# An eight-core encoder layer kernel: the first input transfers reordered and capped in number, constants moved to another queue, an early one-column activation

**Profiler page.** How to read it: one execution, slowest core, us unless ns; L and a number is a source line. 1 busy time by engine, 2 the same in 40 slices (tenths; PEclk the granted TensorE clock), 3 DMA queues, 4 the chain that set the end, 5 groups by cost and what they waited for, 6 DMA issues and landing times.

```text
span 1144.3 us, 18479 instructions; the slowest of 8 cores (1140.6 to 1144.3 us)
## 1 busy us (share of the span) xinstructions
PE 1082.0 (95%) x5745; PEld 530.3 (46%) x5854; DVE 580.2 (51%) x1005; ACT 544.2 (48%) x980; POOL 39.6 (3%) x56
## 2 busy tenths in 40 slices
PE   3898988989798999999999999999999999999998
PEld 1354456666443544444444444444444444444443
DVE  3567957776555644444444465435251616070707
ACT  3788778888688422222222245342425151606060
POOL 0000000000122000000000000000000000000000
PEclk9999999999998999999999999999999999999999
DMA  9935521341290571112220640040404040404007
GB/s 290 231 137 194 177 73 34 60 96 33 61 226 10 127 132 31 21 24 37 38 38 0 197 98 1 1 74 1 74 1 74 1 74 1 75 0 74 1 1 294
DMA packets 28140, 89.01 MB, mean 78 GB/s; under 512 B 2576, under 2 KB 14992, under 8 KB 21648
## 3 DMA queue, kind: packets, MB, share of 16 engines
q0 software_dynamic: 7072, 36.96, 18.3%
q1 hardware_dynamic: 20976, 50.86, 13.8%
HBM read 110.10 MB, written 12.58 MB: 107 GB/s over the span
## 4 chain that ended last, share of the span: by engine, by line
PE 82%; ACT 6%; issue 5%; DVE 4%; DMA 3%; ACTq 0%; SPq 0%; POOL 0%; DVEq 0%; POOLq 0%
PE ps L725 19%; PE ps L737 19%; PE ps L661 14%; PE ps L675 5%; PE ps L702 5%; PE ps L494 4%; DMA arena<-w_qkv 3%; PE ps L512 2%; PE ps L672 2%; PE ps L474 2%; PE ps L525 2%; DVE arena L944 1%; PE ps L467 1%; PE ps L542 1%; ACT arena L846 1%
## 5 line engine op out<-in xcount | busy, mean ns | idle before, releaser
L1138 DVE TENSOR_TENSOR arena<-ps,arena 128x512 f32<-128x512 f32 x256 | 176.9, 692 | 255.7 <-PE ps L737 220.6
L725 PE MATMUL ps<-arena 128*128 128x512 bf16 x1004 | 221.6, 379 | 1.1
L737 PE MATMUL ps<-arena 128*128 128x512 bf16 x1003 | 221.2, 379 | 1.1
L917 ACT ACTIVATE arena<-ps 128x512 f32<-128x512 f32 x128 | 76.3, 596 | 242.5 <-PE ps L725 241.8
L661 PE MATMUL ps<-arena 128*128 128x512 bf16 x752 | 179.9, 379 | 0.8
L725 PEld LDWEIGHTS ps<-arena 128*128 128x128 bf16 x1024 | 100.4, 98 | 120.7
L737 PEld LDWEIGHTS ps<-arena 128*128 128x128 bf16 x1024 | 100.0, 98 | 121.0
L883 ACT ACTIVATE arena<-ps,vec 128x512 f32<-128x512 f32 x96 | 66.0, 687 | 179.5 <-PE ps L661 179.5
L1103 DVE TENSOR_TENSOR arena<-arena,ps 128x512 f32<-128x512 f32 x96 | 66.0, 688 | 130.8 <-PE ps L675 94.0
L661 PEld LDWEIGHTS ps<-arena 128*128 128x128 bf16 x768 | 75.1, 98 | 90.4
L828 ACT ACTIVATE arena<-ps 128x512 bf16<-128x512 f32 (+1 forms) x184 | 86.1, 554 | 7.3 <-PE ps L512 6.9
(11 more groups left out here) (110 smaller groups left out, 960.2 us busy)
## 6 DMA issues: line engine op xcount, KB each, us to landing
arena<-xT SPq DMA_DIRECT2D x23, 1024.0 KB, 7.3
arena<-w_ff POOLq DMA_DIRECT2D x16, 1024.0 KB, 12.7
arena<-w_gate POOLq DMA_DIRECT2D x8, 1024.0 KB, 9.8
y<-arena SPq DMA_DIRECT2D x15, 512.0 KB, 2.7
arena<-w_qkv SPq DMA_DIRECT2D x6, 1024.0 KB, 14.4
xscratch<-arena SPq DMA_DIRECT2D x64, 64.0 KB, 2.0
arena<-xscratch SPq DMA_DIRECT2D x2, 2048.0 KB, 21.7
arena<-nabias POOLq DMA_DIRECT2D x4, 832.0 KB, 7.9
```

Of the source, the lines that this page charges most:

```text
L725: ins = e.matmul(ff_bank(g)[:], lhsT=w1s[s][:, k, fc * 128:(fc + 1) * 128], rhs=h2T[:, k, tb * 512:(tb + 1) * 512], start=(k == 0), stop=( ...
L737: ins = e.matmul(ff_bank(g)[:], lhsT=w2s[s][:, fc, d * 128:(d + 1) * 128], rhs=aTs[s][:, fc, tb * 512:(tb + 1) * 512], start=(fc == 0), st ...
L917: e.activation(out=t, in_=ff_bank(48 * grp + i)[:], func=AF.Relu).then_inc(a_rl, 1)
L1138: e.tensor_tensor(out=x1[tb][:, d, :], in0=ff_bank(g)[:], in1=x1[tb][:, d, :], op=ALU.add).then_inc(v_f2, 1)
```

**Timings so far.**

- time, median of 3: 1146.79 us
- profiled execution, its time: 1145.79 us
- its span on the slowest core (core 2): 1144.3 us
- spans of the eight cores: 1140.6 to 1144.3 us
- PE busy: 1082.0 us (95%)
- DVE busy: 580.2 us (51%)
- ACT busy: 544.2 us (48%)
- PE busy in 0 to 10, 10 to 20, 20 to 30, 30 to 40 us: 0.00, 5.36, 5.29, 9.56 us
- DMA in 10 to 20, 20 to 30, 30 to 40 us: 336, 349, 299 GB/s

**Computes.**

```
h = rmsnorm(x, norm1_g)                       # x: (4, 4096, 1024) float32
z = h @ w_in                                  # columns: NA q, k, v (512 each), Fourier input 512,
                                              #   memory q 512, three gates of 1024
gates = sigmoid(z[..., 2560:] + b_gate)
y_na  = neighbourhood_attention_2d(rmsnorm(q), rmsnorm(k), v, na_rpb) @ w_na_o
y_f   = fourier_mix(u) @ w_f                  # real part of a 2-D DFT over (positions, channels)
y_mem = memory_cross_attention(rmsnorm(qm), rmsnorm(mem_k), mem_v) @ w_mem_o
x = x + (g0 * y_na + g1 * y_f + g2 * y_mem) @ w_out
x = x + relu(rmsnorm(x, norm2_g) @ w_ff1)^2 @ w_ff2
```

**Modification.** The order of the first transfers and the waits between them are new; the two small tensors of constants are asked for by ScalarE; ScalarE then squares one column, which needs only a memset of VectorE. Block 1's sums, roots and scaling stand after item 0 and not after item 1, and the cast of the third weight after item 5 and not after item 3. The bytes moved and the rest of the arithmetic are the same.

```diff
-SUMS_AFTER = {1: 1, 7: 2, 10: 3, ...}
+SUMS_AFTER = {0: 1, 7: 2, 10: 3, ...}
-CAST_AFTER = {1: 1, 3: 2}
+CAST_AFTER = {1: 1, 5: 2}
...
         def sync_prog(e):
-            e.dma_start(out=cst[:], in_=cst_d).then_inc(d_cst, 16)
-            e.dma_start(out=vec[:], in_=vecs_d).then_inc(d_cst, 16)
             e.dma_start(out=xb[0][:, 0:1024], in_=xt_d[0][:, 0:1024]).then_inc(d_xa, 16)
             e.dma_start(out=xb[0][:, 1024:2048], in_=xt_d[0][:, 1024:2048]).then_inc(d_x[0], 16)
-            load_w(0)
-            for n in range(1, NBLK):
-                if n >= 3:
-                    e.wait_ge(v_h, 8 * (n - 2))
-                src = memt_d if n == MEM_BLK else xt_d[h_block(n)]
-                e.dma_start(out=xb[n % 3], in_=src).then_inc(d_x[n % 3], 16)
-                if n == 1:
-                    load_w(1)
-                elif n == 2:
-                    e.wait_ge(v_cw, 1)
-                    e.wait_ge(a_cw, 1)
-                    load_w(2)
+            load_wa(0)
+            load_wb(0)
+            e.wait_ge(d_x[0], 16)
+            load_block(1)
+            e.wait_ge(d_wa[WORDER[0][0]], 16)
+            load_wa(1)
+            e.wait_ge(d_wb[WORDER[0][0]], 16)
+            load_wb(1)
+            e.wait_ge(d_x[1], 16)
+            e.wait_ge(v_cw, 1)
+            e.wait_ge(a_cw, 1)
+            load_wa(2)
+            e.wait_ge(d_wa[WORDER[1][0]], 16)
+            load_wb(2)
+            e.wait_ge(d_wb[WORDER[1][0]], 16)
+            load_block(2)
+            e.wait_ge(d_wa[WORDER[2][0]], 16)
+            for n in range(3, NBLK):
+                e.wait_ge(v_h, 8 * (n - 2))
+                load_block(n)
...
         scalar_prog, ahead of token_squares(0):
+            e.dma_start(out=cst[:], in_=cst_d).then_inc(d_cst, 16)
+            e.dma_start(out=vec[:], in_=vecs_d).then_inc(d_cst, 16)
+            e.wait_ge(v_one, 1)
+            e.activation(out=vec2[:, 3:4], in_=vec2[:, 2:3], func=AF.Square).then_inc(a_warm, 1)
...
         vector_prog:
+            e.memset(vec2[:, 2:3], 1.0).then_inc(v_one, 1)
             e.memset(Va[:, :, :, 64:65], 1.0).then_inc(v_one, 1)
```

More of the change, by code:

```diff
@@ L62 @@
 LAST_Q = ITEMS.index(("q", 3, 3))
-SUMS_AFTER = {1: 1, 7: 2, 10: 3, 15: 4, 17: 5, 21: 6, 24: 7, 27: 8, 30: 9, 33: 10, 36: 11, 39: 12, 42: 13, 45: 14, 48: 15, 51: 16}
+SUMS_AFTER = {0: 1, 7: 2, 10: 3, 15: 4, 17: 5, 21: 6, 24: 7, 27: 8, 30: 9, 33: 10, 36: 11, 39: 12, 42: 13, 45: 14, 48: 15, 51: 16}
 SQ_AFTER = {5: 2, 8: 3, 10: 4, **{i: n + 1 for i, n in SUMS_AFTER.items() if 4 <= n < NBLK - 1}}
-CAST_AFTER = {1: 1, 3: 2}
+CAST_AFTER = {1: 1, 5: 2}
 WU_AFTER, QZ_AFTER = (36, 43), 56
@@ L238, in build @@
         d_wkv, d_wu = sem("d_wkv"), sem("d_wu")
+        a_warm = sem("a_warm")
         v_vec2, v_one = sem("v_vec2"), sem("v_one")
@@ L296, in sync_prog, with load_wa, load_wb, load_block @@
         def sync_prog(e):
-            e.dma_start(out=cst[:], in_=cst_d).then_inc(d_cst, 16)
-            e.dma_start(out=vec[:], in_=vecs_d).then_inc(d_cst, 16)
+            def load_wa(n):
+                wi, stage = WORDER[n]
+                e.dma_start(out=wst[stage][:, 0:4, :], in_=wqkv_d[wi][:, 0:4, :]).then_inc(d_wa[wi], 16)
+            def load_wb(n):
+                wi, stage = WORDER[n]
+                e.dma_start(out=wst[stage][:, 4:8, :], in_=wqkv_d[wi][:, 4:8, :]).then_inc(d_wb[wi], 16)
+            def load_block(n):
+                src = memt_d if n == MEM_BLK else xt_d[h_block(n)]
+                e.dma_start(out=xb[n % 3], in_=src).then_inc(d_x[n % 3], 16)
             e.dma_start(out=xb[0][:, 0:1024], in_=xt_d[0][:, 0:1024]).then_inc(d_xa, 16)
             e.dma_start(out=xb[0][:, 1024:2048], in_=xt_d[0][:, 1024:2048]).then_inc(d_x[0], 16)
[L301 to L304, removed]
-            load_w(0)
-            for n in range(1, NBLK):
-                if n >= 3:
-                    e.wait_ge(v_h, 8 * (n - 2))
-                src = memt_d if n == MEM_BLK else xt_d[h_block(n)]
-                e.dma_start(out=xb[n % 3], in_=src).then_inc(d_x[n % 3], 16)
-                if n == 1:
-                    load_w(1)
-                elif n == 2:
-                    e.wait_ge(v_cw, 1)
-                    e.wait_ge(a_cw, 1)
-                    load_w(2)
+            load_wa(0)
[18 more added lines that the diff above has]
+                load_block(n)
             e.wait_ge(p_it, len(ITEMS))
@@ L977, in vector_prog @@
             e.wait_ge(v_vec2, 2)
-            e.wait_ge(v_one, 1)
+            e.wait_ge(v_one, 2)
             def fold_wu(half):
```

**Effect.** Run time stayed within half a per cent, up by 0.24%.

The changed kernel takes 1148.81 us (median of 21 runs) against 1146.79 us, a ratio of 1.0024 with a 95% interval of 1.0016 to 1.0032. Timed again later beside its parts it gave 1.0016 (1.0006 to 1.0026). Executions in which half the chip ran at a lower clock are left out of the ratios, on both sides. The profiled execution took 1147.94 us.

What follows compares the result with a forecast made beforehand. TensorE's waits in the first 40 us, then ScalarE, were taken to bound; 0.9 + 0.7 = 1.6 us and up to 1.7 from the clock, less the cast, left 1.4 us saved: about 1145.3 us, range 1142.8 to 1147.4.

Steps and rivals of the forecast that it cites:

- the change acts on the first 40 us alone: Kernel start: TensorE waits there for transfers and normalisation, is 95% busy behind it, so what is won should stay won.
- Block 1's chain: Before item 2: earlier transfers and sums ahead of item 1 start item 2 near 26.6 instead of 28.20 us, 1.6 us.
- first term: First transfers: block 0 asked for at 1.06 and not 1.99 us, so the whole row lands about 0.9 us earlier.
- The 0.7 us from putting the sums ahead of item 1: Block 1's sums, behind item 1: a 1.1 us delay goes, less 0.4 lost at a lower clock.
- the 1.7 us from a clock that stays up: Items 2 and 3 on TensorE: their 5.27 us shrink by up to 1.7 us if the clock stays up.
- What is given back: ScalarE behind item 5: the third weight's cast, 1.91 us, moves from otherwise idle time into work that bounds.
- net shift of -1.8 to -0.2 us: Start of ScalarE's head squares against 36.52 us, with item 5 ending between 33.5 and 35.1 us; 1.4 us taken as saved.
- The way named for the other side: First transfers: three in flight run dry, third weight and block 2 land some 3 us later, 1149.5 us; slower given 0.09.

**Why the prediction was wrong.**

The prediction was 1145.3 us, 1.5 us faster; the kernel came out 2.0 us slower by the medians, 2.75 us by the ratio.

**The step that failed: "the change acts on the first 40 us alone", so that what is won there stays won.** The main cause of the slowdown lies at the end of the kernel. The new waits make SyncE's program 208 instructions long instead of 203; the engine stops for 0.34 us ahead of its instruction 204 (counted from 0), and that is now the issue of the very last output transfer, which then also lands in 3.5 instead of 2.6 us. The end of the kernel waits for it on every core: from the last matmul's start to the end it takes 5.4 instead of 4.2 us. With five waits that do nothing added to the kernel before, it had the same stop and the same long tail, and took 0.89 ± 0.54 us more on the mean core, 1.07 ± 1.04 us on the slowest. With forty added to the changed kernel, the stop fell elsewhere, the tail was 4.4 us, and its time was level with the kernel before, 0.9998 (0.9989 to 1.0008).

That this stop is the loading of code is likely and not shown: on core 0 of the changed kernel an 8.2 KB transfer on an instruction queue starts 1.8 us behind that last issue, before it came 4.8 us behind it and after the end of the program, and the two stops of a program are 128 instructions apart. Why the landing is late too, which is 0.9 of the 1.2 us, stays open. The Trainium skill, Runtime: NRT & Kernel Launch, section "Instruction fetch mechanics", has code refilled in blocks of 256 instructions and the cost of crossing one "mostly hidden". Here the stops are 128 apart, and one that falls on the last transfer is not hidden.

**The middle of the kernel was touched as well.** The change also adds four instructions to ScalarE's program and one to VectorE's, and these engines stop at fixed instruction numbers too. Two of the stops, 0.28 and 0.35 us, used to fall while the engine worked on something long; now they fall on its waiting start, near 241 and 255 us. The stretch in which they lie, from the last scaled block to the last Fourier item, takes 148.9 to 149.0 us in all five profiles of kernels with the new counts and 148.3 to 148.4 in all six with the old ones, on every core without a clock fall in it. That 0.6 us is about what the start had won. No kernel was run with these instructions alone added, so this rests on the traces.

**The clock took back some of it too.** Where TensorE met the same pause of 1.0 and 0.9 us near 56 us with its clock falling to half, the way from block 3's scaling to block 4's took 13.9 us and not 12.2. A fall near 160 us cost 1.3 us more, one near 366 us about 1 to 2.5. With both tables alone changed, which leaves tail and instruction counts as they were, a core spent 1.9 ± 1.4 us more at half clock and the kernel took 1.44 ± 0.59 us longer. With unread matmuls in these pauses no core fell in them, and the changed kernel was still 1.64 ± 0.32 us behind the kernel before treated alike, with tails of 5.8 and 4.3 us. How much of the slowdown the clock makes is less sure than the tail: for the whole change the time at half clock differs by 0.9 ± 1.5 us, and without its long tail the changed kernel was 0.09 ± 0.88 us from the kernel before on the slowest core and 0.82 ± 0.48 us above it on the mean core, which the 0.6 us of the moved stops nearly fill. The Trainium skill, TensorE: Matmul & The Clock Gate, Part 1, says that the slow matmuls at a kernel's start differ in number from run to run of the same kernel. The runs show such a scatter for falls inside the kernel: cores of the kernel before end at 1141.3 us on the average where their mean clock is 0.997, and at 1147.5 where it is 0.988.

**Block 1's chain was read rightly, its first term was mis-sized.** The prediction took 0.9 us from the earlier first issue. Block 1's square started 0.3 us earlier in the median, 19.2 against 19.5 us; over all profiles it is 19.2 to 19.7 us in the five with the new order of transfers and 19.5 to 20.1 in the six with the old, some 0.4 us on the average. Its transfer is asked for at 9.90 us and no longer in the first 5 us. Whether that wait ate the rest was not tried. The 0.7 us from putting the sums ahead of item 1 came in that profile, and so did the 1.7 us from a clock that stays up: item 2 at 27.46 us, two items in 3.61 us. The clock stayed up there on 6 of 8 cores, and in a second profile of the same kernel on 3 of 8, so this part was partly luck of the execution.

**What is given back was named, and a bit too small.** The prediction had ScalarE's third cast moving from idle time into bound work, with a net shift of -1.8 to -0.2 us, and took 1.4 us as saved. From block 1's square to block 2's it is 19.4 us without a fall near 28 us and 21.1 us with one, before 19.9 us: -0.5 or +1.2. By itself the moved cast costs 2.00 ± 0.61 us; by itself the moved sum costs 1.53 ± 0.70, because ScalarE then still sits waiting for the third weight until 36 us. Together they win little: block 2's square starts at 38.8, 39.0, 39.8 and 40.0 us (medians) in the four profiles with the changed start, and at 39.4, 40.3 and 40.9 in the three with the old one.

**The way named for the other side was not it.** It had the capped transfers running dry and the third weight late, 1149.5 us. The time was near, the mechanism wrong: DMA moved 340 GB/s from 20 to 30 us against 349 before, and ScalarE cast the third weight without waiting for it.

**What to carry to other kernels.**

Here an edit that added an instruction at an engine's start moved every later stop of that engine to other work. Before timing an edit like it, count each engine's instructions and look in the trace for short stops at fixed instruction numbers: if one lands on the last transfer, five waits more or less are worth 1 us of an 8-core kernel, and one that moves out from under a long operation costs its 0.3 us. A gain at the start is worth only what is left behind the next pauses of TensorE; there the clock may fall, and of eight cores the one on which it fell most tends to set the time, so compare the cores' clocks over several executions and not in one profile. Moving one piece of work of a chain that two engines share may cost until the other is moved too.

**What the runs showed that was not expected.**

- SyncE stops for 0.34 to 0.45 us ahead of its instructions 76 and 204, with the old order of transfers and with the new. With the issue of the last transfer at 204 that transfer lands 0.5 to 1.2 us later after its issue than otherwise.
- ScalarE and VectorE stop for about 0.28 and 0.35 us at fixed instruction numbers, also 128 apart (VectorE ahead of 443, 571, 699 and so on). Most of these stops cost nothing; five instructions more, 240 us earlier, exposed two of them.
- Twenty-seven matmuls that nobody reads, in pauses that sum to 6 to 7 us, made the kernel before 2.72 us faster (0.9979), with 5.7 us less at half clock per core.
- Two pauses of equal length meet a falling clock in one kernel and not in the other. In the profile before none of 8 cores fell near 56 us, with the transfers alone changed 6 of 8.
- One profile misleads on this: the eight cores of the profile before average 10.6 us at half clock, 73 timed runs of it 13.6 us.
